# Order of the attention pairs within a query tile: differential pairs between plain pairs

### What does this kernel compute?

```python
def attend(q, k, v):                      # per block of 128 queries
    s = jnp.einsum('bqhgd,bkhd->bhgqk', qblk, k).astype(jnp.float32) * scale
    p = jax.nn.softmax(s, axis=-1)
    return jnp.einsum('bhgqk,bkhe->bqhge', p.astype(v.dtype), v)

def mix(...):
    o_a = attend(q_a, k_a, v_a)           # 6 heads, width 64, a key of its own each
    o_g = attend(q_g, k_g, v_g)           # 6 heads, width 64, 2 key heads
    o1 = attend(q_d[..., 0], k_d[..., 0], v_d)   # 4 differential heads, width 32
    o2 = attend(q_d[..., 1], k_d[..., 1], v_d)
    o_d = rms_norm(o1 - lam * o2, diff_g) * (1.0 - lam_init)
    return jnp.einsum('bse,ed->bsd', concatenate([o_a, o_g, o_d]), w_out)

def block(...):                           # 2 layers, context then latents
    x = x + gate1 * mix(...)
    x = x + gate2 * hier_moe(...)
```

### Which lines change?

The ten pairs of a tile are taken in the order 0, 1, 2, 6, 3, 7, 8, 4, 5, 9. The steps with a turning are then 0, 1, 2, 4, 5, 7, 8 and 9 of a tile, in place of 0 to 5, 7 and 9, and the units are turned and multiplied in the order 0, 1, 2, 3, 6, 4, 5, 7. Subtracted rows that wait lie in the dead tokens of query tile 1, no longer in `modrow`, and the wait for the stores of `modrow` becomes a wait for the query transposes of that tile. ScalarE copies the first half of a tile's output in step 8 in place of 7.

```diff
--- before.py
+++ after.py
@@ -72,6 +72,24 @@
 
 
 UNIT_OF = {0: 0, 1: 1, 2: 2, 3: 3, 4: 4, 5: 5, 7: 6, 9: 7}
+
+
+ORDER = (0, 1, 2, 6, 3, 7, 8, 4, 5, 9)
+
+TURN_AT = [i for i, p in enumerate(ORDER) if p in UNIT_OF]
+
+QUERY_STEP = 8
+TURNS_BEFORE_QUERIES = sum(i <= QUERY_STEP - 2 for i in TURN_AT)
+
+
+def turn_of(i):
+
+    return UNIT_OF[ORDER[i]], TURN_AT.index(i)
+
+
+def turn_of_pair(p):
+
+    return TURN_AT.index(ORDER.index(p))
 
 
 def value_columns(u):
@@ -270,7 +288,7 @@
         pr = [[ring[:, 3 * 4096 + 768 * (2 * s + k):3 * 4096 + 768 * (2 * s + k + 1)] for k in range(2)]
               for s in range(2)] + [[ring[:, 4 * 4096 - 1024:4 * 4096 - 256], q_tok[0][:, 0:768]]]
         prT = [work[:, 1536 * s:1536 * (s + 1)] for s in range(2)]
-        dbuf = modrow[:, 0:768]
+        dbuf = q_tok[1][:, 0:768]
         dctx = ckvT[:]
         facT = ckvT[0:16, :]
 
@@ -1084,18 +1102,18 @@
                     n = 2 * k + m
                     act.wait_ge(m_ready, l * NS + n + 1)
                     v = pr[k % 3][m][:, 0:P if t == 0 else 768]
-                    c = MAPS * (t % 2) + 2 * p + m
+                    c = MAPS * (t % 2) + 2 * ORDER[p] + m
                     act.activation(v, v, ACT.Exp, bias=negm[:, 2 * (k % 3) + m:2 * (k % 3) + m + 1], scale=-1.0,
                                    accum_out=sums[:, c:c + 1]).then_inc(exp_done, 1)
 
                 def probsT(k, b):
 
                     t, p = divmod(k, N_PR)
-                    u = UNIT_OF[p]
-                    to = prT[u % 2]
-                    act.wait_ge(pt_done[b], units_before(l, t, u, b) + 1)
-                    if t * N_U + u >= 2:
-                        act.wait_ge(pv_done, l * NUT + t * N_U + u - 1)
+                    _, v = turn_of(p)
+                    to = prT[v % 2]
+                    act.wait_ge(pt_done[b], units_before(l, t, v, b) + 1)
+                    if t * N_U + v >= 2:
+                        act.wait_ge(pv_done, l * NUT + t * N_U + v - 1)
                     if t == 0:
                         act.activation(to.rearrange("p (a n) -> p a n", a=2)[:, :, 0:P],
                                        ps[:, 4, 0:2 * P].rearrange("p (a n) -> p a n", a=2),
@@ -1116,9 +1134,9 @@
                     t, p = divmod(k, N_PR)
                     if p == 3 and t >= 1:
                         out_copy(t - 1, 1)
-                    if p == 7:
+                    if p == 8 and t < NT:
                         out_copy(t, 0)
-                    turns = 2 <= k < NP + 2 and (k - 2) % N_PR in UNIT_OF
+                    turns = 2 <= k < NP + 2 and (k - 2) % N_PR in TURN_AT
                     if turns:
                         probsT(k - 2, 0)
                     if k < NP:
@@ -1406,7 +1424,7 @@
                     else:
                         i_ = ps[:, 2 * m:2 * m + 2, 0:384]
                         o_ = pr[k % 3][m].rearrange("p (a n) -> p a n", a=2)
-                    ts(o_, i_, -pair_of(p)[4], None, ALU.mult, ALU.min, accum_out=col).then_inc(m_ready, 1)
+                    ts(o_, i_, -pair_of(ORDER[p])[4], None, ALU.mult, ALU.min, accum_out=col).then_inc(m_ready, 1)
 
                 def mod_copy(j):
                     dve.wait_ge(mod_done, l * N_MOD + j + 1)
@@ -1417,14 +1435,15 @@
                 def probsT(k):
 
                     t, p = divmod(k, N_PR)
-                    u = UNIT_OF[p]
-                    dve.wait_ge(pt_done[1], units_before(l, t, u, 1) + 1)
-                    dve.wait_ge(pv_done, l * NUT + t * N_U + u - 1)
-                    cp(prT[u % 2][:, 512:1024], ps[:, 5, :]).then_inc(pt_evac[1], 1)
+                    _, v = turn_of(p)
+                    dve.wait_ge(pt_done[1], units_before(l, t, v, 1) + 1)
+                    dve.wait_ge(pv_done, l * NUT + t * N_U + v - 1)
+                    cp(prT[v % 2][:, 512:1024], ps[:, 5, :]).then_inc(pt_evac[1], 1)
 
                 def difference(k):
 
-                    t, p = divmod(k, N_PR)
+                    t, i = divmod(k, N_PR)
+                    p = ORDER[i]
                     n = P if t == 0 else 768
                     c = MAPS * (t % 2) + 2 * p
                     dve.wait_ge(exp_done, l * NS + 2 * k + 2)
@@ -1437,12 +1456,12 @@
                     if p in (6, 8):
                         to = dbuf if t else dctx
                         if p == 8:
-                            dve.wait_ge(pt_done[min(t, 1)], units_before(l, t, 6, min(t, 1)) + 1)
+                            dve.wait_ge(pt_done[min(t, 1)], units_before(l, t, turn_of_pair(7), min(t, 1)) + 1)
                         elif t >= 2:
-                            dve.wait_ge(pt_done[1], units_before(l, t - 1, 7, 1) + 1)
+                            dve.wait_ge(pt_done[1], units_before(l, t - 1, turn_of_pair(9), 1) + 1)
                         elif t == 1:
-                            for j in range(2):
-                                dve.wait_ge(s_rowout[j], 128 * (l + 1))
+
+                            dve.wait_ge(qt_done, l * 2 * NT + 4)
                     stt(to, p2, coef[:, 1:2], p1, ALU.mult, ALU.add).then_inc(d_ready, 1)
 
                 def mean_squares(t):
@@ -1529,9 +1548,9 @@
                             mixer_bias()
                     if k >= N_PR and mod_of_step(k) is not None:
                         mod_copy(mod_of_step(k))
-                    if k - 2 >= N_PR and (k - 2) % N_PR in UNIT_OF:
+                    if k - 2 >= N_PR and (k - 2) % N_PR in TURN_AT:
                         probsT(k - 2)
-                    if k >= 1 and (k - 1) % N_PR >= 6:
+                    if k >= 1 and ORDER[(k - 1) % N_PR] >= 6:
                         difference(k - 1)
                     if p == 0 and t >= 2:
                         factors_copy(t - 2)
@@ -1989,7 +2008,7 @@
                 def scores(k):
 
                     t, p = divmod(k, N_PR)
-                    block_, plane, rows, n, _ = pair_of(p)
+                    block_, plane, rows, n, _ = pair_of(ORDER[p])
                     if p == 0:
                         pe.wait_ge(qt_evac_d, l * NT + t + 1)
                         pe.wait_ge(qt_evac_a, l * NT + t + 1)
@@ -2027,8 +2046,9 @@
 
                 def probsT(k):
 
-                    t, p = divmod(k, N_PR)
-                    u = UNIT_OF[p]
+                    t, i = divmod(k, N_PR)
+                    p = ORDER[i]
+                    _, u = turn_of(i)
                     if p < 6:
                         pe.wait_ge(exp_done, l * NS + 2 * k + 2)
                         ab = pr[k % 3]
@@ -2037,7 +2057,7 @@
                         ab = [dbuf if t else dctx, pr[k % 3][0]]
                     pe.wait_ge(pt_evac[0], units_before(l, t, u, 0))
                     if t == 0:
-                        if p == 7:
+                        if i == QUERY_STEP - 1:
                             pe.wait_ge(qt_evac_d, l * NT + 2)
                         for m in range(2):
                             last = tr(ps[:, 4, m * P:(m + 1) * P], ab[m][:, 0:P])
@@ -2046,11 +2066,11 @@
                     for b in range(3):
                         if b >= 1:
                             pe.wait_ge(pt_evac[b], units_before(l, t, u, b))
-                        if p == 7 and b < 2 and t + 1 < NT:
+                        if i == QUERY_STEP - 1 and b < 2 and t + 1 < NT:
                             pe.wait_ge((qt_evac_d, qt_evac_a)[b], l * NT + t + 2)
-                        if p == 7 and b == 2:
+                        if i == QUERY_STEP - 1 and b == 2:
                             pe.wait_ge(ms_used, l * NT + t)
-                        if p == 9 and b == 0:
+                        if i == N_PR - 1 and b == 0:
                             pe.wait_ge(fT_copied, l * NT + t)
                         for j in range(4 * b, 4 * b + 4):
                             m, c = divmod(j, 6)
@@ -2060,16 +2080,16 @@
                 def values(k):
 
                     t, p = divmod(k, N_PR)
-                    u = UNIT_OF[p]
-                    w = prT[u % 2]
-                    pe.wait_ge(pt_evac[0], units_before(l, t, u, 0) + 1)
+                    u, v = turn_of(p)
+                    w = prT[v % 2]
+                    pe.wait_ge(pt_evac[0], units_before(l, t, v, 0) + 1)
                     if t >= 1:
-                        pe.wait_ge(pt_evac[1], units_before(l, t, u, 1) + 1)
-                        pe.wait_ge(pt_evac[2], units_before(l, t, u, 2) + 1)
-                    if t == 1 and u == 0:
+                        pe.wait_ge(pt_evac[1], units_before(l, t, v, 1) + 1)
+                        pe.wait_ge(pt_evac[2], units_before(l, t, v, 2) + 1)
+                    if t == 1 and v == 0:
                         pe.wait_ge(s_vcache, l * 32 + 32)
-                    if u % 4 == 0 and t * N_U + u >= 4:
-                        pe.wait_ge(o_evac, l * 2 * NT + 2 * t + u // 4)
+                    if v % 4 == 0 and t * N_U + v >= 4:
+                        pe.wait_ge(o_evac, l * 2 * NT + 2 * t + v // 4)
```

(14 more changed lines are left out.)

### What does the profiler show before the change?

How to read it: one execution, slowest core, us unless ns; L and a number is a source line. 1 busy time by engine, 2 the same in 40 slices (tenths; PEclk the granted TensorE clock), 3 DMA queues, 4 the chain that set the end, 5 groups by cost and what they waited for, 6 DMA issues and landing times.

```text
span 1390.7 us, 21925 instructions
## 1 busy us (share of the span) xinstructions
PE 1236.9 (89%) x7828; PEld 720.1 (52%) x7828; DVE 714.1 (51%) x1702; ACT 437.3 (31%) x975; POOL 234.9 (17%) x337
## 2 busy tenths in 40 slices
PE   4999999999989969988959999899998995999871
PEld 3445556767666734433425554676666663444330
DVE  0344446777835525544514453567786444555542
ACT  3122145766621201111112112667665111111101
POOL 1220021110031112211111001211111211122112
PEclk9899999999999979999969999999999996999985
DMA  9800186300073487999960005870103436799955
GB/s 347 307 15 0 59 307 205 114 33 23 25 254 125 173 342 238 361 374 370 313 190 14 1 1 181 289 199 17 47 32 106 168 99 242 253 378 342 359 159 173
DMA packets 75912, 251.52 MB, mean 181 GB/s; under 512 B 6583, under 2 KB 15424, under 8 KB 63184
## 3 DMA queue, kind: packets, MB, share of 16 engines
q1 hardware_dynamic: 56080, 183.26, 35.4%
q0 software_dynamic: 19264, 64.98, 16.3%
q10 hardware_dynamic: 432, 1.36, 0.2%
HBM read 219.12 MB, written 32.13 MB: 181 GB/s over the span
## 4 chain that ended last, share of the span: by engine, by line
PE 71%; DMA 13%; DVE 6%; issue 5%; ACT 1%; DVEq 1%; POOL 1%; SPq 1%; POOLq 0%; ACTq 0%
PE ps L1949 19%; PE ps L2140 10%; PE ps L1838 9%; DMA x_rows<-arena,idx 8%; PE ps L2023 8%; PE ps L2296 6%; PE ps L2076 5%; PE ps L2290 4%; PE ps L2338 3%; PE ps L1863 3%; DVE ring L1409 2%; DMA ring<-in_w_mod 2%; PE ps L2331 1%; DMA arena<-in_moe_w_down 1%; DMA hT_region<-h_rows,idx 1%
## 5 line engine op out<-in xcount | busy, mean ns | idle before, releaser
L1949 PE MATMUL ps<-ring,hT_region 128*128 128x512 f32 (+1 forms) x640 | 271.3, 580 | 3.4 <-ACT hT_region L1034 3.4
L1949 PEld LDWEIGHTS ps<-ring,hT_region 128*128 128x128 f32 x640 | 121.2, 193 | 135.1 <-issue 134.6
L1409 DVE TENSOR_SCALAR_CACHE_REDUCE ring<-ps 128x768 f32<-128x768 f32 (+1 forms) x168 | 132.7, 820 | 99.0 <-PE ps L2023 78.5
L1088 ACT ACTIVATE ring<-ring,negm 128x768 f32<-128x768 f32 (+1 forms) x168 | 137.6, 819 | 28.2 <-DVE ring L1409 28.2
L2140 PE MATMUL ps<-ring,hT_region 128*128 128x384 f32 (+1 forms) x480 | 143.5, 454 | 0.0
L2296 PE MATMUL ps<-ring,hT_region 128*128 x272 | 128.9, 629 | 10.3 <-SPq L614 4.5
L2023 PE MATMUL ps<-arena,qT 64*128 64x384 f32 (+1 forms) x640 | 126.2, 512 | 8.7 <-DVE ring L1409 4.2
L2140 PEld LDWEIGHTS ps<-ring,hT_region 128*128 128x128 f32 x480 | 89.1, 190 | 42.9 <-issue 1.5
L2076 PE MATMUL ps<-work,arena 128*64 128x128 f32 x1600 | 105.4, 278 | 5.6 <-ACT work L1104 4.3
L1104 ACT ACTIVATE work<-ps 128x512 f32<-128x512 f32 x128 | 75.8, 592 | 89.3 <-PE ps L1838 89.3
L1196 ACT ACTIVATE work<-ps 128x256 f32<-128x256 f32 x29 | 11.2, 385 | 283.0 <-PE ps L2296 161.0
(11 more groups left out here) (303 smaller groups left out, 1697.2 us busy)
## 6 DMA issues: line engine op xcount, KB each, us to landing
ring<-in_w_mod SPq DMA_DIRECT2D x22, 2048.0 KB, 9.8
ring<-in_moe_w_gate SPq DMA_DIRECT2D x32, 1024.0 KB, 11.4
ring<-in_moe_w_up SPq DMA_DIRECT2D x32, 1024.0 KB, 14.9
arena<-in_moe_w_down SPq DMA_DIRECT2D x32, 1024.0 KB, 12.7
ring<-in_w_in SPq DMA_DIRECT2D x6, 2048.0 KB, 20.6
arena<-mod_rows POOLq DMA_DIRECT2D x12, 512.0 KB, 5.6
pack<-fac_rows POOLq DMA_DIRECT2D x20, 256.0 KB, 4.4
x_rows<-x POOLq DMA_DIRECT2D x10, 512.0 KB, 3.1
```

The costliest lines, as they stand in the source:

```text
L1088: act.activation(v, v, ACT.Exp, bias=negm[:, 2 * (k % 3) + m:2 * (k % 3) + m + 1], scale=-1.0, accum_out=sums[:, c:c + 1]).then_inc(exp_do ...
L1409: ts(o_, i_, -pair_of(p)[4], None, ALU.mult, ALU.min, accum_out=col).then_inc(m_ready, 1)
L1949: last = mm(ps[:, b, 0:n], hT[:, c, t * P:(t + 1) * P], w[:, c, :], start=(c == 0), stop=(c == KC - 1))
```

### How long did it take before?

| | before |
|---|---|
| median of 3 runs | 1392.1 us (1390.52 to 1394.54) |
| profiled execution, its own time | 1392.47 us |
| its span in the trace | 1390.7 us |
| TensorE busy | 1236.9 us (89%) |
| VectorE busy | 714.1 us (51%) |
| ScalarE busy | 437.3 us (31%) |
| attention matmuls busy: scores L2023, values L2076, turnings and other transposes L1838 | 126.2, 105.4 and 82.3 us |
| row maxima L1409 busy | 132.7 us |

### Faster or slower?

Change in run time: +0.70%.

The kernel with the change takes 1399.93 us (median of 19 runs) against 1390.39 us before (19 runs): ratio 1.0070, 95% interval 1.0056 to 1.0084, so 9.5 us slower. (The three runs of the kernel before that were known to the prediction had a median of 1392.1 us.) The span of the profiled execution went from 1390.7 to 1399.5 us. Steps are counted here by what TensorE does in them: a turning comes two steps behind the scores of its pair and a product three. So with the change steps 5 and 8 have no turning and steps 6 and 9 no product, where before steps 8 and 0 had no turning and steps 9 and 1 no product.

What follows compares the result with a forecast made beforehand. TensorE was taken to bound the latent tiles. Three borders at +0.6 us, the fourth tile's 1.7 less about 1, and about 1 more made about +3.5 per layer, twice +7: 1398.5 us, range 1392 to 1404.

Steps and rivals of the forecast that it cites:

- stalls in the latent tiles: Latent query tiles: steps lacking a turning or product leave TensorE idle; about +3.5 us per layer, twice +7.
- The three row-maximum stalls: Latent tiles, new steps 5, 6 and 9: row maxima leave 0.56 us uncovered in each, 1.7 together.
- The wait behind copy and difference: Latent step 6: VectorE copies (0.69) and subtracts (1.4) after the row maxima, so step 7's turning waits about 0.6 us.
- +0.6 at each border: Each of three latent tile borders of a layer: 2.5 us idle in place of 1.9.
- the parts of a border: Idle at a latent tile border: stalls 1.7, wait before step 7's turning 0.6, small factor transposition about 0.3; given as 2.5 us.
- The ends of the latent stage: First and fourth latent tiles: fourth pays 1.7 us, gets about 1 back; both lose about 1 more through VectorE's extra work.
- the stalls in the middle of the fourth tile: Fourth latent tile: its middle steps cost 1.7 us.
- about 1 got back at that tile's end: End of the fourth latent tile: a difference leaves it, giving about 1 us back.
- extra work of VectorE around step 4: First and fourth latent tiles: VectorE has extra work around step 4, losing about 1 us more.
- the waived wait for the row stores: Dropping the old wait for the row stores gives nothing, as no stall was seen there.

### Why was the prediction right or wrong?

The prediction forecast 1398.5 us, 6.4 us more than the 1392.1 then known for the kernel before, and 1399.9 was measured, 9.5 us more than the 1390.4 measured beside it. The direction and the range held, but the reason given, stalls in the latent tiles, carries only 1 to 2 us of it. That the time came out close is luck.

**The main cause is the context tile, which the prediction left out.** With the new order in the context tile alone the kernel took 1399.3 us, 8.4 over the time before (interval 5.6 to 11); with it in the four latent tiles alone 1391.0, 1.2 over (interval -1 to 5). In the context tile most steps are short (1.1 to 1.9 us, where a full latent step takes 4.41), and the new order puts more of TensorE's work behind row maxima, a subtraction or a copy by another engine: in the second layer gaps of 0.18, 0.23, 0.30 and 1.02 us, where the order before has one of 0.65 and one of 0.27. Around the longest of them TensorE's granted clock fell from 1.00 to 0.50 (2.4 to 1.2 GHz) in the second layer, where it had stayed at 1.00 before, and the first latent scores took 2.93 in place of 1.56 us. From the first context scores to the third latent scores that layer took 27.6 us in place of 22.4. The order itself holds 1.2 us of this (23.5 against 22.3 with idle transposes in the gaps and the clock at 1.00 in both), the clock about 4. With these transposes the kernel with the new context order came back to 1390.9 us, the time before. The same transposes brought the kernel with the old order to 1386.2, whose clock had fallen in the first layer (26.7 us from context to third latent scores there became 22.3). So with the clock held in both, the new context order still costs 4.7 us. By these medians, each known to about 2.5 us, the clock accounts for 3.7 of its 8.4 us; of the other 4.7 the context intervals of the two layers show 2.3, and the rest is not located. Over all executions the mean granted clock fell from 0.952 to 0.947 with the new context order and was 0.955 with the transposes in it.

The Trainium skill (TensorE: Matmul & The Clock Gate, What's actually happening) says that a gate sets this clock by how busy the engine has recently been, and that the point at which it changes varies from run to run. The runs agree with the first: filling the gaps held it at 1.00. Beyond the second, here it varied whether the clock changed at all: of three profiles with the same new context instructions and gaps two show the fall in the second layer (0.50) and one does not (1.00).

In the first layer the clock fell in all five profiles without the idle transposes, whichever the order of the context tile; there the intervals differ little (0.4 us less with the whole change, 1.1 more with the new order in the context tile alone).

Read another way, the trace of the kernel with the new order in the context tile alone accounts for 6.3 of its 8.4 us (1.1 in the first layer, 5.3 in the second, up to the first output product); the other 2 lie within the interval and within what the unchanged parts behind the attention vary (4.5 and 5.1 us over seven traces).

**The three row-maximum stalls were right.** The prediction charged 0.56 us to each step without a turning or a product. After the change the scores of steps 5 and 6 start 3.48 us apart (282.68 and 286.16 us in TensorE's timeline), with 2.95 of TensorE's work in them: 0.53. Behind step 6 it is 0.54 and behind step 9 0.56.

**The wait behind copy and difference was right, a little large.** The prediction had VectorE's copy and difference of step 6 hold up the turning of step 7 by 0.6 us. TensorE sat idle for 0.50 us in front of that turning, for the difference's result. With the difference ahead of the copy a latent tile took 41.69 us in place of 42.12, so 0.43 of it came back.

**+0.6 at each border was right:** 42.12 against 41.57 us from one latent tile's step 9 to the next one's, +0.55; to the last tile's +0.2 and +0.6 in the two layers. Two sums of the prediction are slightly off and change nothing: the parts of a border add up to 2.6 us where it has 2.5, and 7 us on top of 1392.1 make 1399.1 where it has 1398.5.

**The ends of the latent stage were mis-sized.** Beside the three borders the prediction added 1.7 us a layer: the stalls in the middle of the fourth tile (1.7), less about 1 got back at that tile's end, and about 1 for extra work of VectorE around step 4 of the first and fourth tiles. With the new order in the latents alone the middle of a tile did stall for 1.65 us (0.54, 0.54 and 0.57 ahead of the scores of steps 6, 7 and 8). The extra was 0.3 us in the first tile and 0.25 in the fourth, and at the border to the fourth the old order had an extra wait of 0.6 and 0.2 us in the two layers that is gone. The end gave back 2.6 and not 1: one turning and one product (2.9 us) move behind the last scores, and the way from there to the first output product grew by 0.4 only (11.16 to 11.52), because they fill 2.4 of the 3.4 us in which TensorE waited there. By intervals, the first tile from step 0 to step 9 became 0.9 us shorter (the same two pieces of work move behind its step 9 and outweigh 2.0 of stalls), the borders 1.3 and 1.7 longer in the two layers, the end 0.4 longer. So the latents lose about 1 us a layer (0.8 and 1.1) and not 3.5. That error of some 5 us and the missing context tile of 8.4 partly cancelled.

**That the waived wait for the row stores gives nothing** agrees with the run with the new order in the latents alone, which has the new buffer too and gains nothing (1391.0 against 1389.9 us), but the buffer was not tried alone.

### What carries over to other kernels?

A change of order that is argued in the long steps also acts in the short ones: apply it by stage and measure each alone before the sum is believed. Where an engine hands small pieces back and forth, look at the granted clock of the stretch behind it, in each layer separately, since half speed there can cost more than the gaps themselves (here about 4 us against 1.2). When an order pushes work past the end of a stage, look for the idle time that takes it up there: here 2.9 us of moved work cost 0.4.

### What did the runs show of the hardware that was not expected?

Short gaps were enough for the clock: in the context tile of the second layer, up to the fall, no gap between TensorE's rows was longer than 1.02 us. Some 16 to 18 idle transposes of about 0.14 us each in the context tile of a layer kept it at 1.00 in both layers' profiles, and made the kernel before 4.4 us faster (1386.2 against 1390.7 us, ratio 0.9966, interval 0.9948 to 0.9984), as much as its first layer's interval shrank (26.7 to 22.3 us).
